# A two-layer trunk on eight cores: rotation parts one a tile, first retention norm steps later in their steps, last output tile in halves

**Trace summary.** How to read it: one execution, slowest core, us unless ns; L and a number is a source line. 1 busy time by engine, 2 the same in 40 slices (tenths; PEclk the granted TensorE clock), 3 DMA queues, 4 the chain that set the end, 5 groups by cost and what they waited for, 6 DMA issues and landing times.

```text
span 1694.1 us, 29184 instructions; the slowest of 8 cores (1690.9 to 1694.1 us)
## 1 busy us (share of the span) xinstructions
PE 1638.3 (97%) x8296; PEld 769.0 (45%) x8296; DVE 1195.1 (71%) x2115; ACT 711.7 (42%) x1219; POOL 671.1 (40%) x820
## 2 busy tenths in 40 slices
PE   5898999999999999999999999999999999999998
PEld 2444455544444444444444444444444444444443
DVE  4655667576786787678778778776776757768658
ACT  4356777321433324325445444445452133233333
POOL 3313566500041050367767768764561002204002
PEclk9999999999999999999999999999999999999999
DMA  9722012132213224321134233233024122221304
GB/s 238 118 47 41 14 23 51 29 64 39 51 32 63 40 32 73 51 50 26 30 59 64 35 59 60 39 58 56 17 45 75 26 51 51 38 51 25 63 1 199
DMA packets 66856, 92.49 MB, mean 55 GB/s; under 512 B 46480, under 2 KB 46736, under 8 KB 66704
## 3 DMA queue, kind: packets, MB, share of 16 engines
q0 software_dynamic: 16704, 60.82, 22.3%
q1 hardware_dynamic: 49712, 29.72, 6.8%
q10 hardware_dynamic: 288, 0.10, 0.0%
HBM read 132.56 MB, written 8.39 MB: 83 GB/s over the span
## 4 chain that ended last, share of the span: by engine, by line
PE 86%; DVE 5%; issue 4%; DMA 2%; ACT 1%; POOL 1%; DVEq 0%; SPq 0%; POOLq 0%; ACTq 0%
PE pm L1050 38%; PE pm L1060 34%; PE pm L1273 9%; PE pm L1055 1%; PE pm L1376 1%; PE pm L1371 1%; DVE h L1614 1%; PE pm L1367 1%; DMA wring<-wtiles 1%; DMA h<-x 1%; DVE hnT L1647 0%; DVE arena L1987 0%; PE pm L1358 0%; DMA xn<-positions 0%; DVE arena L1685 0%
## 5 line engine op out<-in xcount | busy, mean ns | idle before, releaser
L1614 DVE TENSOR_TENSOR h<-pm,h 128x512 f32<-128x512 f32 x416 | 280.9, 688 | 76.2 <-PE pm L1050 59.8
L1050 PE MATMUL pm<-hnT,wring 128*128 128x512 bf16 (+1 forms) x1408 | 320.2, 384 | 11.3 <-DVE hnT L1647 7.5
L1050 PE MATMUL pm<-wring,arena 128*128 128x512 f16 (+1 forms) x1408 | 321.0, 379 | 1.8 <-DVE arena L1906 1.8
L2003 POOL DMA_DIRECT2D wring<-wtiles x116 | 65.0, 565 | 572.6 <-PE pm L1060 411.9
L1060 PE MATMUL pm<-hnT,wring 128*128 128x512 f16 x960 | 235.6, 379 | 3.0 <-DVE arena L1754 1.1
L1050 PEld LDWEIGHTS pm<-hnT,wring 128*128 128x128 bf16 (+1 forms) x1408 | 136.7, 99 | 170.3 <-issue 20.2
L1050 PEld LDWEIGHTS pm<-wring,arena 128*128 128x128 f16 (+1 forms) x1408 | 136.5, 98 | 162.0 <-issue 2.7
L1817 DVE TENSOR_TENSOR pm<-pm,arena 128x512 f32<-128x512 f32 x80 | 56.0, 699 | 138.5 <-PE pm L1060 138.2
L1060 PEld LDWEIGHTS pm<-hnT,wring 128*128 128x128 f16 x960 | 93.0, 98 | 119.0 <-issue 9.0
L1050 PE MATMUL pm<-wring,hnT 128*128 128x512 bf16 x608 | 142.0, 382 | 0.8 <-DMA wring<-wtiles 0.8
L1414 ACT ACTIVATE junk<-h 128x1024 bf16<-128x1024 f32 x80 | 84.3, 1054 | 112.5 <-DVE h L1614 94.4
(11 more groups left out here) (185 smaller groups left out, 2690.4 us busy)
## 6 DMA issues: line engine op xcount, KB each, us to landing
wring<-wtiles POOLq DMA_DIRECT2D x116, 512.0 KB, 7.7
h<-x SPq DMA_DIRECT2D x16, 512.0 KB, 8.8
out<-arena SPq DMA_DIRECT2D x16, 512.0 KB, 2.7
arena<-arena SPq DMA_TRANSPOSE x80, 2.3
xn<-positions SPq DMA_DIRECT2D x4, 256.0 KB, 5.2
wring<-norm_final_w SPq DMA_DIRECT2D x1, 512.0 KB, 10.3
smask<-c_smask SPq DMA_DIRECT2D x1, 256.0 KB, 12.6
arena<-hgrn_norm_w SPq DMA_DIRECT2D x1, 256.0 KB, 12.5
```

The lines of the kernel that those rows point to most:

```text
L1050: mm = eng.matmul(out, lhsT=lhs[i], rhs=rhs[i], start=i == 0, stop=i == n - 1)
L1614: bk.release(eng.tensor_tensor(out=hs, in0=bk.of(*use)[:, :], in1=hs, op=ALU.add), *use)
L2003: w_in[slot(tag)].mark(eng.dma_start(out=to, in_=dr["wtiles"][issued]), by=16)
```

**Starting point.**

- median of 3 runs: 1696.13 us (1695.69 to 1696.38)
- profiled execution: 1695.69 us, span 1694.1 us on the slowest core, 1690.9 us on the fastest
- TensorE busy: 1638.3 us, 97% of the span
- VectorE busy: 1195.1 us, 71%
- ScalarE busy: 711.7 us, 42%
- GpSimd busy: 671.1 us, 40%
- granted TensorE clock: 0.994 to 0.995 on all cores
- chain that ended last: TensorE 86%, VectorE 5%, issue 4%, DMA 2%

**Reference program.**

```python
def rmsnorm(x, w):
    return x * lax.rsqrt(jnp.mean(x * x, axis=-1, keepdims=True) + EPS) * w

def rotary(x, pos):                       # per head, 256 wide, halves of 128
    x1, x2 = x[..., :half], x[..., half:]
    return jnp.concatenate([x1 * cos - x2 * sin, x1 * sin + x2 * cos], axis=-1)

for layer in range(2):
    hn = rmsnorm(h, norm_mix_w[layer])
    if layer == 0:
        mix = mixer_0(hn) @ even_w_out
    else:
        q, k, v, g = jnp.split(hn @ odd_w_in, odd_pts, axis=-1)
        mix = retention_mixer(q, k, v, g, pos) @ odd_w_out   # 4 heads, chunks of 128
    h = h + mix
    gate, up = jnp.split(rmsnorm(h, norm_ffn_w[layer]) @ ffn_w_in[layer], 2, axis=-1)
    h = h + (silu(gate) * up) @ ffn_w_out[layer]
return rmsnorm(h, norm_final_w)
```

**Modification.** The six rotation parts that were done in pairs behind tiles 8, 10 and 12 are done one behind each of the tiles 8 to 13. The norm steps left over for the first three retention steps stand near the end of the step, not in its middle. The last tile's final norm is done in two halves of 512 columns: two squares, whose sums GpSimd adds and roots; two scales; two stores, the first issued by SyncE, the second by ScalarE.

```diff
@@ -24,6 +24,7 @@
 NT = 4 * T
 NR = 4 * NG
 EPS = 1e-6
+ROOT_D = 1.0 / 32
 TWO_PI = 2.0 * math.pi
 CW1 = 6.28125
 CW2 = TWO_PI - CW1
@@ -555,8 +556,9 @@
 
     def before_retention(t):
         yield from np1.step()
-        if t in (8, 10, 12):
-            yield from rotary((t - 8) // 4, int(t > 8))
+        early = [s for G_, which in ((0, 0), (0, 1), (1, 1)) for s in rotary(G_, which)]
+        if 8 <= t < 14:
+            yield early[t - 8]
 
     def paired(n):
         return n < NT - T and n % T >= 2
@@ -598,8 +600,6 @@
             yield ("r2", n)
         if 1 <= n <= NT and t != 0:
             yield ("ret_state", n - 1)
-        if np1.n < T + 3:
-            yield from np1.step()
         if n == NT + 1:
             for ci in range(2):
                 yield from gate_up(1, npg, 0, 0, 0, ci, 0, begin=True)
@@ -638,6 +638,8 @@
             yield ("used", [("rg", hh, i) for i in range(2)])
         if n % 2 == 0:
             yield from token_pair(n + 2, (3,))
+        if np1.n < T + 3:
+            yield from np1.step()
         if n < NT - T and t == 0:
             yield ("rweight", hh, 0)
         if n < NT - T and t == 2:
@@ -840,6 +842,7 @@
     rnw_in = sig("rnw_in")
     yt_in = [sig("yt_in%d" % i) for i in range(3)]
     mx_in = [sig("mx_in%d" % i) for i in range(2)]
+    out_last = sig("out_last")
     out_done = [sig("out_done%d" % i) for i in range(NOT)]
     dve_step, act_step, pool_step = sig("dve_step"), sig("act_step"), sig("pool_step")
     ident_ok, half_ok, mean_sq, xn_ok = sig("ident_ok"), sig("half_ok"), sig("mean_sq"), sig("xn_ok")
@@ -1405,7 +1408,17 @@
         junk_last = early
         sgt_last = [None, None]
         for s in order:
-            if s[0] == "ms" or (s[0] == "final" and s[1] < T):
+            if s == ("final", T - 1):
+                act.wait_ge(*junk_last)
+                for half in range(2):
+                    hs = slice(half * 512, (half + 1) * 512)
+                    act.wait_ge(*bk.freed("down", 1, 3, T - 1, half))
+                    sq = eng.activation(out=junk[:, hs], in_=h[:, T - 1, hs], func=AF.Square, scale=ROOT_D, accum_out=nst[:, 48 + half:49 + half])
+                    mean_sq.mark(sq, FIN, T - 1, half)
+            elif s == ("final", T):
+                act.wait_ge(ot_ok, ot_ok.at(T - 1, 1))
+                out_last.mark(eng.dma_start(out=ov[:, T - 1, 512:1024], in_=ot[(T - 1) % NOT][:, 512:1024]), by=16)
+            elif s[0] == "ms" or (s[0] == "final" and s[1] < T):
                 p, t = (s[1], s[2]) if s[0] == "ms" else (FIN, s[1])
                 act.wait_ge(*h_ready(p, t))
                 if p > EV:
@@ -1978,6 +1991,13 @@
                 if n >= T:
                     dve.wait_ge(*bk.freed("ret_out", n - T, half))
                 h_add(n % T, half, "ret_out", n, half)
+            elif s == ("final", T):
+                dve.wait_ge(rs_ok, rs_ok.at(T - 1))
+                dve.wait_ge(out_done[(T - 1) % NOT], 16 * ((T - 1) // NOT))
+                for half in range(2):
+                    hs = slice(half * 512, (half + 1) * 512)
+                    ot_ok.mark(eng.scalar_tensor_tensor(out=ot[(T - 1) % NOT][:, hs], in0=h[:, T - 1, hs], scalar=nst[:, 51:52], in1=fw[:, hs],
+                                                        op0=ALU.mult, op1=ALU.mult), T - 1, half)
             elif s[0] == "final" and s[1] >= 1:
                 u = s[1] - 1
                 dve.wait_ge(fw_in, 16)
@@ -2033,6 +2053,11 @@
                 if p == RT and t < 2:
                     pool.wait_ge(rope_sin, rope_sin.at(4 * ROPE - 1))
                 xn_ok.mark(eng.tensor_scalar(out=xn[t % NXN][:], in0=h[:, t, :], scalar1=nst[:, 32 + t:33 + t], scalar2=1.0, op0=ALU.mult, op1=ALU.mult), p, t)
+            elif s == ("final", T):
+                pool.wait_ge(mean_sq, mean_sq.at(FIN, T - 1, 1))
+                pool_step.mark(eng.tensor_scalar(out=nst[:, 50:51], in0=nst[:, 48:49], scalar1=nst[:, 49:50], scalar2=EPS, op0=ALU.add, op1=ALU.add))
+                pool.wait_ge(pool_step, pool_step.n)
+                rs_ok.mark(eng.tensor_tensor(out=nst[:, 51:52], in0=nst[:, 50:51], in1=nst[:, 62:63], op=ALU.pow), T - 1)
             elif s[0] == "final" and s[1] >= 1:
                 rs_ok.mark(root(FIN, s[1] - 1), s[1] - 1)
             elif s[0] == "scan":
@@ -2154,9 +2179,12 @@
             yt_in[n % 3].mark(eng.dma_start_transpose(out=yT[n % 3], in_=y_sb[n % 2]), n, by=16)
         sp.wait_ge(*bk.filled("d4", last_pair[1]))
         fw_in.mark(eng.dma_start(out=fw, in_=dr["norm_final_w"].partition_broadcast(128)), by=16)
-        for t in range(T):
+        for t in range(T - 1):
             sp.wait_ge(ot_ok, ot_ok.at(t))
             out_done[t % NOT].mark(eng.dma_start(out=ov[:, t, :], in_=ot[t % NOT]), by=16)
+        sp.wait_ge(ot_ok, ot_ok.at(T - 1, 0))
+        out_done[(T - 1) % NOT].mark(eng.dma_start(out=ov[:, T - 1, 0:512], in_=ot[(T - 1) % NOT][:, 0:512]), by=16)
+        sp.wait_ge(out_last, 16)
         for i in range(NOT):
             sp.wait_ge(out_done[i], out_done[i].n)
```

**Effect.** Change in run time: -0.13%.

The kernel takes 1693.82 us (median of 21 runs), against 1695.90 us before (median of 21): ratio 0.9987, 95% interval 0.9981 to 0.9993. It is faster by 2.1 us or 0.13%, and the interval leaves room for 1.2 to 3.2 us.

What follows compares the result with a forecast made beforehand. TensorE, busy 97% of the span, sets the pace; only its gaps and the tail can be won. 1.2 + 0.6 + 0.9 = 2.7 us takes 1696.1 to 1693.4 us, between 1691.9 and 1695.2.

Steps and rivals of the forecast that it cites:

- Rotations: First rotation projections: one part a tile leaves two waits of 0.60 us, so 2.39 us of TensorE waiting becomes 1.20, 1.2 won.
- Norm steps of the retention: Third retention step: with the flip behind it, the correction add comes about 1.2 us earlier; 0.6 us taken as won.
- Tail: After TensorE's last matmul: halved square 0.4 us, halved scale and store 0.6, less 0.1 for added instructions; net 0.9 us.
- halved squares: Tail: the last square of 1.06 us becomes halves, only the second following the last add; 0.4 us won.
- 0.1 us that the forecast gave back: Tail: two more instructions from the halving cost 0.1 us.
- halved store: Tail: first half sent 0.6 us sooner, half of the last store's 1.2 us data movement left behind the scale; 0.6 us won.
- The strongest way to slower: First retention steps: moved flips disturb four banks, costing some 2 us beyond gains, second store queue late; 1698 us; slower 0.04.

**Why the prediction was right, and where it was not.**

The measured outcome is 1693.82 us, 2.1 us under the 1695.90 us of before. Its main cause is that TensorE waits less for PSUM banks at the first rotations: spreading the six rotation parts alone took the kernel to 1694.2 us against 1696.2, 2.0 us, and cut the stretch from the first rotation to the first scores from 37.94 to 36.49 us on nearly every core. The time by itself would not show it, as the ratio's interval of 0.9950 to 1.0002 just takes in no change; the stretch does. These 1.45 us are half of the 2.9 us by which the traced parts of the kernel shrank. Forecast were 1693.4 us and a gain of 0.16%; measured were 0.13%. The forecast gain of 2.7 us lies between the 2.1 us of the times and the 2.9 us of the trace, and that it came this near was partly luck: two of its three terms were 0.25 and 0.31 us too small and the third 0.32 us too large.

- **Rotations, forecast 1.2 us, measured 1.45.** The reasoning was that the pairs waited 0.25, 0.60 and 1.54 us because of which bank follows which, and that single parts would still run twice into a bank whose residual add is being done. Counted from the order of the work, the down products of tiles 8 to 13 take banks 1 and 2, 3 and 5, 4 and 0, and the same again, and the six parts take 4, 5, 0, 1, 2, 3: behind tile 9 a part wants bank 5 and behind tile 10 bank 0, both just filled by the tile. The trace after shows those two waits, 0.50 and 0.60 us, and none of the others. That it is the turn of the banks and not VectorE's load was shown by leaving the parts in pairs and changing only their banks: no wait was left, the stretch fell to 35.07 us and the kernel took 1692.95 us against 1696.2. The full change on such banks has the same 35.07 us and took 1691.9 us against 1696.35. The forecast was 0.25 us short in this term, because a wait costs more than the idle time in its row. In the trace after, the rotation matmuls with waits of 0.50 and 0.60 us began 1.11 and 1.21 us after the transposes ahead of them, where without a wait it is 0.45 us: the two cost 0.66 and 0.76 us. With some 0.16 us more for each, the three waits of before come to 2.87 us, which is what the stretch lost when all of them went, and the two that stayed to 1.42.
- **Norm steps of the retention, forecast 0.6 us, measured 0.91 in the full change.** The named mechanism was right: the correction add had stood behind the eviction of a flip, now it comes first, and the wait for it fell from 1.72 to 1.17 us; up to there 0.6 us are won. Two things were missed. VectorE's large weight subtractions also became shorter, 1.22 and 1.48 us in place of 2.27 and 2.18, most likely because GpSimd's work lies differently beside them; that is read from the rows, and no run moved GpSimd's work alone. And the terms don't add: moving the norm steps alone brings 0.88 us, but spreading the rotations alone already brings 0.65 us there and shortens the same wait for the correction add from 1.72 to 1.33 us. In the trace the norm steps are worth only 0.26 us beside them, and in the times nothing: with the norm steps put back the kernel took 1693.7 us against 1696.35, 2.7 us less.
- **Tail, forecast 0.9 us, measured 0.58.** This is the step that failed: the halves were priced nearly right, what they add was not. The halved squares brought 0.51 us, forecast 0.4: GpSimd begins 2.40 us after the start of the last adds, not 2.91. But its work to the scale then takes 1.33 us in place of 1.06, since the sum of the two halves takes 0.45 us where the product of before took 0.19; that alone is over twice the 0.1 us that the forecast gave back for all that is added. And the halved store brought 0.32 us, not 0.6: it lands in 2.1 us in place of 2.6, but the last half is issued 1.49 us after the start of the scale, the whole one 1.36. The Trainium skill, "DMA: Bandwidth & Descriptors", section "Anatomy of one DMA — SWDGE (gpsimd) path", puts a part of about 2.0 us on each DMA that doesn't shrink with its size, for the queues of GpSimd. The stores of SyncE and ScalarE here agree in kind, not in size: half the bytes took off 0.5 us of 2.6, so the part that stays is about 1.6 us, an estimate from these two landing times.
- **The strongest way to slower**, that flips moved behind the rotations would disturb the banks of the retention by some 2 us, didn't come: the first 24 us of the retention are 0.87 us shorter on all 8 cores.

The three stretches sum to 2.9 us, the median fell by 2.1. The stretches are those from the first rotation to the first scores, from there to the last residual adds, and from those to the end. In the profiled execution after, the first rotation began on average 1.3 us later than before, ahead of everything that was changed; over all cores and all eight profiles that start lies anywhere from 723.5 to 727.6 us. The six other changed kernels fell by 0.2 us less to 0.4 us more than their stretches did. The time is that of the slowest core; the median span over all cores, in the runs that the ratios go by, was 1690.4 us for the full change and 1692.9 us for the kernel before as timed with the experiments, 2.5 us more. So part of the 0.8 us may lie in which core came last, and part in the start. That is argued, not shown: the full change was profiled once, and what the rest is stays open.

**What to carry to other kernels.**

When a matmul waits for an elementwise engine that is itself partly idle, write down which PSUM bank each neighbour takes before moving work about: here a table of six bank numbers took 2.9 us off the stretch around the rotations with the order untouched, and the reordering, on the banks that the counter dealt out, brought half of that. Gains read from neighbouring waits are not to be added up before checking that they aren't the same wait: two changes of 0.65 and 0.88 us gave 0.91 together. And where the path runs through a chain of small instructions, each half that is added brings its own sum, issue and completion; price those from rows before counting the halved part.

**What the runs showed of the hardware.**

One VectorE instruction, a subtraction of 128x2048 bf16 with two SBUF inputs, took 1.21 us when GpSimd was idle or late and up to 2.30 us when GpSimd was in the middle of its own work. It goes the other way too. From the timeline of core 3, in the kernel with the norm steps alone moved, VectorE and GpSimd at the same moment:

```profile
766.71 1.22 DVE L1938 TENSOR_TENSOR wring<-wring 128x2048 bf16<-128x2048 bf16 x1
766.72 1.26 POOL L2010 TENSOR_SCALAR nst<-nst 128x1 f32<-128x1 f32 x1
```

GpSimd's instruction on one element a partition took 1.26 us, where it takes 0.19 elsewhere; it ended as VectorE's did. Whoever comes second seems to pay. The Trainium skill, "GPSIMD Engine Reference", section "1. Specifications", says that GpSimd shares its SBUF interfaces with VectorE and contends with instructions that have two SBUF inputs; the rows agree. So a shift of 0.7 us on GpSimd, an engine that is 40% busy, went with 0.65 us less on TensorE's path; that the shift is what brought them is read from the rows, no run moved GpSimd's work alone.
